# The head of a fused two-block transformer kernel: x loaded whole behind the first modulation chunk, two chunks multiplied as rounded and low parts, and row spreads done as transposes

**Profile.** One profiled execution on the slowest core, in us unless ns is written; L12 is line 12 of the kernel. 1 busy time (PEld: TensorE's weight loads), 2 busy tenths in 40 slices (PEclk: granted clock), 3 DMA queues, 4 the chain that ended last, 5 costly groups with the idle time before them and its releaser, 6 DMA issues. The chain is left out here.

```text
span 2433.8 us, 33823 instructions
## 1 busy us (share of the span) xinstructions
PE 2394.8 (98%) x12088; PEld 1995.5 (82%) x12088; DVE 1459.3 (60%) x2340; ACT 951.4 (39%) x1759; POOL 982.1 (40%) x776
## 2 busy tenths in 40 slices
PE   9999999999999999999999999999999999999998
PEld 4888888887888888888888888887877888888886
DVE  5865656476464446446454653445576666798878
ACT  4443434344133444434434520234243333444443
POOL 1323132222482222222222232311357666699785
PEclk9999999999999999999999999999999999999999
DMA  8513131223453221222122244211314444644442
GB/s 308 175 35 124 36 106 60 87 72 114 148 191 96 83 60 59 70 84 74 52 74 78 83 139 172 96 52 44 95 48 152 160 160 147 233 161 159 147 148 86
DMA packets 87144, 271.92 MB, mean 112 GB/s; under 512 B 10056, under 2 KB 10184, under 8 KB 82000
## 3 DMA queue, kind: packets, MB, share of 16 engines
q1 hardware_dynamic: 64560, 184.37, 22.7%
q10 hardware_dynamic: 22432, 85.60, 10.9%
HBM read 198.08 MB, written 58.23 MB: 105 GB/s over the span
## 5 line engine op out<-in xcount | busy, mean ns | idle before, releaser
L743 POOL CAST w_hi<-raw 128x1024 fp32r<-128x1024 f32 x112 | 120.5, 1076 | 1079.2 <-issue 369.7
L2999 PE MATMUL ps<-act_hi,w_hi 128*128 128x512 f32 x1248 | 499.0, 400 | 1.9 <-DVE act_lo L2641 1.1
L3001 PE MATMUL ps<-act_hi,w_lo 128*128 128x512 f32 x1248 | 488.5, 391 | 0.0
L3000 PE MATMUL ps<-act_lo,w_hi 128*128 128x512 f32 x1248 | 486.7, 390 | 0.0
L745 POOL TENSOR_TENSOR w_lo<-raw,w_hi 128x1024 fp32r<-128x1024 f32 x112 | 278.0, 2482 | 9.0
L3001 PEld LDWEIGHTS ps<-act_hi,w_lo 128*128 128x128 f32 x1248 | 234.2, 188 | 52.0
L2999 PEld LDWEIGHTS ps<-act_hi,w_hi 128*128 128x128 f32 x1248 | 234.6, 188 | 45.1 <-DVE act_lo L2641 1.5
L3000 PEld LDWEIGHTS ps<-act_lo,w_hi 128*128 128x128 f32 x1248 | 234.9, 188 | 40.6
L3015 PE MATMUL ps<-act_hi,w_hi 128*128 128x512 f32 x384 | 150.2, 391 | 1.6 <-POOL w_lo L745 1.2
L3017 PE MATMUL ps<-act_lo,w_hi 128*128 128x512 f32 x384 | 149.6, 390 | 0.0
L3019 PE MATMUL ps<-act_hi,w_lo 128*128 128x512 f32 x384 | 118.3, 389 | 0.0
(11 more groups left out here) (548 smaller groups left out, 5843.0 us busy)
## 6 DMA issues: line engine op xcount, KB each, us to landing
raw<-in_w_stream_dram SPq DMA_DIRECT2D x192, 512.0 KB, 3.6
x_own_f<-a_dram SPq DMA_DIRECT2D x32, 512.0 KB, 5.7
a_dram<-stage SPq DMA_DIRECT2D x18, 512.0 KB, 6.2
ada<-in_w_ada_dram SPq DMA_DIRECT2D x4, 2048.0 KB, 21.5
spill<-res ACTq DMA_DIRECT2D x16, 512.0 KB, 4.9
gate_dram<-gate_sb ACTq DMA_DIRECT2D x32, 256.0 KB, 2.0
stage<-spill ACTq DMA_DIRECT2D x16, 512.0 KB, 4.1
act_lo_f<-a_dram SPq DMA_DIRECT2D x16, 512.0 KB, 5.4
```

The lines of the kernel that those rows point to most:

```text
L743: nc.gpsimd.tensor_copy(w_hi[:, s, :, :], raw[:, s, :, :]).then_inc(S["w_hi"], 1)
L2999: nc.tensor.matmul(out, wh, xh, start=start, stop=False, skip_group_check=onto)
L3000: nc.tensor.matmul(out, wh, xl, start=False, stop=False, skip_group_check=onto)
L3001: return nc.tensor.matmul(out, wl, xh, start=False, stop=stop, skip_group_check=onto)
```

**Old kernel.**

- median of three runs: 2439.33 us (2436.28 to 2440.31)
- profiled execution, first to last instruction (no other time of it is given): 2433.8 us
- TensorE busy: 2394.8 us, 98%
- VectorE, ScalarE, GpSimd busy: 60%, 39%, 40%
- mean granted TensorE clock: 0.996 of 2.4 GHz
- stretch from the start to the last step of the first two tiles: 73.2 us

**Task.**

```python
def rmsnorm(x, g):
    y = xf * lax.rsqrt(jnp.mean(xf * xf, axis=-1, keepdims=True) + RMS_EPS)
    return y * g
def adaln(cond, w_ada, b_ada):
    m = jax.nn.silu(cond) @ w_ada + b_ada          # 1024 -> 3 * 1024
    return jnp.split(m, 3, axis=-1)
shift, scale, gate = adaln(c, w_ada, b_ada)
shift_c, scale_c, gate_c = adaln(c_ctx, w_ada, b_ada)
h = rmsnorm(x, norm_g) * (1 + scale[:, None]) + shift[:, None]
hc = rmsnorm(ctx, norm_g) * (1 + scale_c) + shift_c
q, k, v, za, u, bg, cg, zc = jnp.split(h @ w_in, SPLIT_POINTS, axis=-1)
```

**Change tried.** SP loads x whole behind chunk 0, then chunk 1, tiles 0 and 1, chunk 2, chunk 3; chunks 1 and 2 come in two halves with a semaphore each. Chunk 1 and chunk 3 are multiplied wholly in parts, chunk 2 wholly plain. A low part is written over the chunk itself (`ada_r` lies where `ada` lies). The low parts of chunk 1 are VectorE's, those of chunk 3 GpSimd's for the first two quarters and VectorE's for the last two. TensorE takes chunk 3 behind the steps k = 0 and 1 of both tiles. GpSimd's wait ahead of tile 0 goes. Three fillers stand ahead of the sums in place of one. Every spread becomes a transpose of the same operands. Two semaphores are given other names in place of new ones.

```diff
+        ada_r = alloc(st, "ada_r", [P, 4, KT, BANK], R)
-        ADA_OUT = [0, 1, 4, 5]
+        ADA_LOW = [ada_r[:, 1], ada_r[:, 2], ada_r[:, 0], ada_r[:, 3]]
+        ADA_OUT = [0, 1, 0, 5]
+        ADA_HALF = [None, "ada_half1", "ada_half2", None]
...
             def ada_load(n):
+                rows = w_ada[n].rearrange("p (k c) -> p k c", k=KT)
+                if ADA_HALF[n] is None:
+                    sp.dma_start(ADA_SLOT[n], rows).then_inc(S[ADA_IN[n]], 16)
+                else:
+                    sp.dma_start(ADA_SLOT[n][:, 0:4, :], rows[:, 0:4, :]).then_inc(S[ADA_IN[n]], 16)
+                    sp.dma_start(ADA_SLOT[n][:, 4:8, :], rows[:, 4:8, :]).then_inc(S[ADA_HALF[n]], 16)
             ada_load(0)
             sp.dma_start(res[:, 0:4, :], x_t[:, 0:4, :]).then_inc(S["x_in"], 16)
-            ada_load(1)
             sp.dma_start(res[:, 4:6, :], x_t[:, 4:6, :]).then_inc(S["kv_in"], 16)
             sp.dma_start(res[:, 6:8, :], x_t[:, 6:8, :]).then_inc(S["x_rest"], 16)
-            ada_load(2)
+            ada_load(1)
             tile_load(0)
             tile_load(1)
+            ada_load(2)
             ada_load(3)
...
-            pool.wait_ge(S["const_ready"], 5)
             split(0, 0, free=False)
             split(0, 1, free=False)
+            for j in range(2):
+                pool.wait_ge(S["c_sig"], 9 + 2 * j)
+                nc.gpsimd.tensor_tensor(ada_pair(ADA_LOW[3], j), ada_pair(ADA_SLOT[3], j), act_hi[:, 4 + j, :].bitcast(F),
+                                        ALU.subtract).then_inc(S["const_ready"], 1)
...
+            def ada_hi(n, j):
+                act.wait_ge(S["ada_half1" if n == 1 and j >= 2 else ADA_IN[n]], 16)
+                nc.scalar.activation(act_hi[:, j + (4 if n == 3 else 0), :], ada_pair(ADA_SLOT[n], j), ACT.Copy
+                                     ).then_inc(S["c_sig"], 1)
...
             for k in range(4, KT):
                 x0_square(k)
+            ada_hi(1, 0)
+            ada_hi(1, 1)
+            norm_rms("x0")
+            ada_hi(1, 2)
+            ada_hi(1, 3)
             ada_row(1)
-            norm_rms("x0")
-            ada_hi()
...
-            norm_hi("x0", {2: [lambda: ada_row(2)],
+            norm_hi("x0", {2: [lambda: ada_row(2)] + [lambda j=j: ada_hi(3, j) for j in (0, 2, 1, 3)],
...
             dve.drain().then_inc(S["acc_done"], 8)
+            ada_lo(1, 0)
+            ada_lo(1, 1)
+            norm_rstd("x0")
+            ada_lo(1, 2)
+            ada_lo(1, 3)
             modulation(0)
-            norm_rstd("x0")
-            ada_lo()
...
                 x_scaled(k + 1)
+                if k == 2:
+                    ada_lo(3, 2)
+                    ada_lo(3, 3)
                 x_low(k)
...
-                    last = nc.tensor.matmul(ps[:, b * BANK + t * P:b * BANK + (t + 1) * P],
-                                            rt[:, j:j + 1].to_broadcast([P, P]), ident, start=True, stop=True)
+                    last = nc.tensor.transpose(ps[:, b * BANK + t * P:b * BANK + (t + 1) * P],
+                                               rt[:, j:j + 1].to_broadcast([P, P]), ident)
...
+            def ada_parts(n, js):
+                out = ps[0:4, ADA_OUT[n] * BANK:(ADA_OUT[n] + 1) * BANK]
+                for j in js:
+                    pe.wait_ge(S["const_ready"], 4 + j if n == 1 else 11)
+                    for k in range(2 * j, 2 * j + 2):
+                        high = act_hi[:, j + (4 if n == 3 else 0), (k % 2) * BANK:(k % 2 + 1) * BANK]
+                        nc.tensor.matmul(out, cond4r[:, k, :], high, start=(k == 0), stop=False)
+                        last = nc.tensor.matmul(out, cond4r[:, k, :], ADA_LOW[n][:, k, :], start=False,
+                                                stop=(k == KT - 1))
+                return last
...
             clock_kept(3)
-            ada_plain(1, KT).then_inc(S["ada_used"], 1)
             turn_rows(0)
-            clock_kept(1)
+            clock_kept(3)
             sum_squares("x0")
+            ada_parts(1, range(0, 2))
+            spread("x0")
+            ada_parts(1, range(2, 4)).then_inc(S["ada_used"], 1)
             turn_rows(1)
-            spread("x0")
-            ada_plain(2, 4)
-            ada_parts()
-            ada_plain(3, KT).then_inc(S["ada_used"], 1)
+            ada_plain(2).then_inc(S["ada_used"], 1)
...
-            for k in range(4):
+            for k in range(2):
                 first_rows(0, [k])
+                if k == 0:
+                    pe.wait_ge(S["ada_rows"], 3)
                 first_rows(1, [k])
-                if k == 0:
-                    turn_rows(2)
-                    turn_rows(3)
+            ada_parts(3, range(4)).then_inc(S["ada_used"], 1)
+            turn_rows(2)
+            first_rows(0, [2])
+            turn_rows(3)
+            first_rows(1, [2])
+            first_rows(0, [3])
+            first_rows(1, [3])
             first_rows(0, range(4, 6))
```

More of the change, by code:

```diff
@@ L99 @@
 mq_split_lo kv_hi kv_lo kv_out kv_in x_rest mm_scores mm_max mm_probs mm_norm mm_pt mm_pt_hi mm_pt_lo mm_pv mm_out rstd_copied act_read
-a_relu a_sq kept_z kept_t set_in6 y_ready y_out
+a_relu a_sq kept_z kept_t ada_half1 y_ready ada_half2
 issued""".split()
@@ L111 @@
          "rstd_wide": ("mm_pt", 32), "y_scaled": ("mm_probs", 32),
[L112 removed]
+         "spread_again": ("mm_scores", 32), "set_in6": ("ada_half1", 16), "y_out": ("ada_half2", 16)}
 def program(nc, x_t, ctx_t, ctx_r, mem_t, cond_t, small, lam4, consts, rope, band_t, strip_t,
@@ L167, in program @@
         rs16 = alloc(st1, "rs16", [P, 2, NT])
+        st = ExitStack()
+        ada_r = alloc(st, "ada_r", [P, 4, KT, BANK], R)
+        st.close()
         st = ExitStack()
@@ L212, in program, with ada_pair @@
         ADA_SLOT = [ada[:, 1], ada[:, 2], ada[:, 0], ada[:, 3]]
-        ADA_OUT = [0, 1, 4, 5]
+        ADA_LOW = [ada_r[:, 1], ada_r[:, 2], ada_r[:, 0], ada_r[:, 3]]
+        ADA_OUT = [0, 1, 0, 5]
         ADA_IN = ["ada_in0", "ada_in1", "ada_in2", "strip_in"]
+        ADA_HALF = [None, "ada_half1", "ada_half2", None]
+        def ada_pair(buf, j):
+            return buf[:, 2 * j:2 * j + 2, :].rearrange("p k c -> p (k c)")
         gate_c = res[:, 0, :]
@@ L727, in _ @@
                     sp.dma_start(y_t[:, k, x], res[:, k, x]).then_inc(S["y_out"], 16)
-            sp.wait_ge(S["y_out"], 32 * KT)
+            sp.wait_ge(S["y_out"], LEFT["y_out"] + 32 * KT)
         @block.gpsimd
@@ L1942, in _, with ada_lo @@
                                     ).then_inc(S["c_sig"], 1)
[L1944 to L1950, removed]
+            def ada_lo(n, j):
+                dve.wait_ge(S["c_sig"], 5 + j if n == 1 else 10 + 2 * (j - 2))
+                nc.vector.tensor_tensor(ada_pair(ADA_LOW[n], j), ada_pair(ADA_SLOT[n], j),
+                                        act_hi[:, j + (4 if n == 3 else 0), :].bitcast(F), ALU.subtract
+                                        ).then_inc(S["const_ready"], 1)
             def modulation(h):
@@ L3052, in spread, with ada_plain @@
                     j = 8 * (r % 2) + t
-                    last = nc.tensor.matmul(ps[:, b * BANK + t * P:b * BANK + (t + 1) * P],
-                                            rt[:, j:j + 1].to_broadcast([P, P]), ident, start=True, stop=True)
+                    last = nc.tensor.transpose(ps[:, b * BANK + t * P:b * BANK + (t + 1) * P],
+                                               rt[:, j:j + 1].to_broadcast([P, P]), ident)
                 last.then_inc(S["rstd_spread"], 1)
-            def ada_plain(n, rows):
+            def ada_plain(n):
                 pe.wait_ge(S[ADA_IN[n]], 16)
-                for k in range(rows):
+                for k in range(KT):
+                    if k == 4 and ADA_HALF[n] is not None:
+                        pe.wait_ge(S[ADA_HALF[n]], 16)
                     last = nc.tensor.matmul(ps[0:4, ADA_OUT[n] * BANK:(ADA_OUT[n] + 1) * BANK], cond4[:, k, :], ADA_SLOT[n][:, k, :],
@@ L3795, in _ @@
                 j = KT * (NORM["x3"] % 2) + t
-                wide = nc.tensor.matmul(bank(5 + 2 * (t // 4), t % 4 * P, (t % 4 + 1) * P),
-                                        rt[:, j:j + 1].to_broadcast([P, P]), ident, start=True, stop=True)
+                wide = nc.tensor.transpose(bank(5 + 2 * (t // 4), t % 4 * P, (t % 4 + 1) * P),
+                                           rt[:, j:j + 1].to_broadcast([P, P]), ident)
             wide.then_inc(S["rstd_spread"], 1)
@@ L3832, in final_spread @@
                     j = 8 * (r % 2) + 4 * c + t
-                    last = nc.tensor.matmul(bank(b, t * P, (t + 1) * P), rt[:, j:j + 1].to_broadcast([P, P]), ident,
-                                            start=True, stop=True)
+                    last = nc.tensor.transpose(bank(b, t * P, (t + 1) * P), rt[:, j:j + 1].to_broadcast([P, P]), ident)
                 last.then_inc(S[sent], 1)
```

4 lines of the change are left out of this document (1 added, 3 removed).

**Forecast.** TensorE, busy 98% of the span, was taken to bound the kernel. Rows ending 4.2 us later less 1.3 from spreads gave +2.9 us on 2439.33: 2442.2 us, range 2435.8 to 2446.5.

**Outcome.** The edit hardly moved the run time (+0.23%).

The changed kernel takes 2443.25 us (median of nine runs, 2441.60 to 2445.40) beside 2437.76 for the kernel before (nine runs, 2436.28 to 2440.31): a ratio of 1.0023 [1.0015, 1.0032], slower by 5.5 us. The profiled execution has a span of 2439.8 us and took 2441.60, so 1.8 us lie around this span. A second profile of either kernel was taken later: 2436.8 us (its execution 2438.85) for the kernel before, 2444.2 (2446.02) for the changed one.

What follows compares the result with a forecast made beforehand.

Steps and rivals of the forecast that it cites:

- Taking turns whole: GpSimd casts or subtracts overlapping VectorE instructions of two SBUF operands: each waits for the other's whole instruction; argued from 3.40 us.
- then 3.7 us of parts: 57.4: Fourth chunk: TensorE idles from 50.4 to 53.7, then its matmuls in parts take 3.7 us, ending at 57.4.
- such a fall: A second clock fall in one of TensorE's two waits, 3.3 and 2.4 us; priced about like the clock's 1.9.
- GpSimd first: Rival, chance 0.2: at 27.0 GpSimd's cast starts before VectorE's low part; second chunk ends 2.4 us later, 2444.6 us.
- 2433.8 us, which lies 5.5 us under the median of 2439.33; I take what lies around the span as unchanged: Starting point: the profiled span of the kernel before, with 5.5 us around it kept, giving 2442.2 after the change.
- The sum's +2.9: Whole kernel: 4.2 us lost by the end of the first two tiles' rows, less 1.3 gained by spreads behind.
- together 1.3: Transposed spreads behind the head: x1 0.9, memory 0.2, x3 nothing, kernel's end 0.2; between 0.5 and 2.2 us.
- the terms of 0.9 and 0.2: Gains behind the head: x1's spread from 1.95 to 1.07 us, 0.9; the memory's, of 4 records, 0.2.
- the term of nothing: x3's spread: its gain goes into the 2.04 us wait for a low part made without it; nothing won.
- turns at no cost: Rival, chance 0.2: GpSimd and VectorE do not delay each other and the clock stays; rows end at 71.7, 2436.5 us.
- the work count: Rival, chance 0.05: the time falls by TensorE's work saved, 7.3 us less, to 2432.0.
- Transposes that leave the clock down: Rival, chance 0.1: x's spread as transposes does not restore the clock; third chunk starts at half clock, 1.9 us lost, 2444.1.

Runs made afterwards that it cites:

- the run with the later splits alone: Changed kernel with GpSimd waiting for the second chunk's four low parts before it splits tile 0: 2441.87 us, ratio 1.0019.
- Filling one gap alone: Changed kernel with nine unread products in place of three ahead of x's column sums: 2442.31 us, ratio 1.0024.
- Both together: Changed kernel with nine unread products ahead of x's sums and GpSimd's first split behind the second chunk's last low part: 2442.81 us, ratio 1.0022.

**Why the prediction was right, and where it was not.**

It forecast 2442.2 us and no change, on the slow side; the time is 2443.25 and within the range, and the ratio, 0.23%, lies just past the bound of 0.2%. The parts did not all come out.

*The head, in the order forecast.* The last add ends at 26.9 (forecast 27.0), the sums at half clock at 30.4 (30.2), the first pair of low parts at 30.2 (30.4), the second at 35.5 (36.2), the turn at 37.7 (37.9), the four half steps at 50.4 (50.4), and the fourth chunk's parts start at 53.2 (53.7). Taking turns whole, which was argued from one low part of 3.40 us, is what the profiles show. The Trainium skill, "SBUF — State Buffer", section "SBUF: two separate sides", states it as a lock on a shared pair of ports that whoever starts first keeps for the whole instruction, against VectorE instructions with two SBUF inputs; the 0.17 us instruction that took 2.32, and the two orders, agree with it.

*The term that was too small: "then 3.7 us of parts: 57.4".* The parts took 5.4 because the clock fell again in the wait ahead of them. The text kept such a fall for the range's top only; five of seven profiles have it. The rows end at 78.9 where the sum said 77.4, and with the fall taken away (three unread products) they end at 77.4.

*The rival that is no rival: GpSimd first, 0.2.* Its working holds: it put the last low part at 38.6 and 2444.6 us, and the second profile has it at 38.5. But it is not another way that the kernel could go: the same kernel goes either way from one execution to the next, since landing and last add fall together. Four of its first nine times are at 2445.05 to 2445.40, four at 2441.60 to 2442.15, and the median, 2443.25, is the one between; in the second series of eleven the groups are less clear (one at 2439.37, four at 2441.4 to 2442.0, six from 2443.4 to 2446.0). The forecast gave one order 0.45 and the other 0.2, where the executions are about evenly split and the median lies between the two. Its price of 2.4 us held at the turn (2.9 later, 0.7 of it the later start); the third fall of the clock, 1.7 us, came on top.

*The step that failed: "2433.8 us, which lies 5.5 us under the median of 2439.33; I take what lies around the span as unchanged".* In most runs 1.8 to 2.1 us lie around a span (at most 3.4), so the profiled execution was probably one of about 2435.6 to 2435.9, quicker than any of the three times shown, and the median of nine is 2437.76, not 2439.33. The sum's +2.9 was thus added to a start 1.6 us too high, while the change is +5.5, or 2.6 more. The two errors have opposite signs and leave 1.05 us: that the number came so close is in part luck. Between the profiles, the head with VectorE first is 5.6 us longer than before where the sum had 4.2, it is longer by 4.6 more with GpSimd first, and of the 1.3 gained behind it nothing shows.

*Spreads behind the head: "together 1.3".* Not settled by the times. From the rows' end to the last instruction the two profiles before take 2360.6 and 2363.3 us and the two after 2360.9 and 2360.8, and ten profiles whose code is the same behind the head take 2360.8 to 2364.5. Where two kernels differ in the spreads of x1 and the memory alone, one pair of traces gives 0.83 and 0.16 us, near the terms of 0.9 and 0.2; only the 0.16 is beyond what equal code differs by there. x3's wait stays 2.0, as forecast, but TensorE's waits of that kind sum to 3.3 in place of 2.3 in every profile with the transpose: its gain goes into a wait, as the term of nothing said. Against the kernel before, x1's gain goes into the longer wait for `mkv_out`.

*The other rivals.* No profile has turns at no cost, and the work count (2432.0) is the plainest miss: 5.5 us less of TensorE's work, 5.5 us more time. Transposes that leave the clock down did not matter in the changed kernel, where eight matmuls stand ahead of them and the clock is back by 34; in the run with the later splits alone it came back while the eight transposes ran (their 1.88 us, and 0.86 in the mean of 34 to 36). In the kernel with the transposes alone 1.4 of 2.4 us went to work at half clock behind the shorter spread, but the second profile of the kernel before had its clock down behind matmuls too.

**What to carry to other kernels.**

Before work is moved from the bounding engine to others, look at what these do at the same moment: here a low part on VectorE beside a split on GpSimd was no second pair of hands but a queue, and four on one engine were 2 us quicker than two on each. A wait on TensorE costs its length and can cost more by what runs at half clock behind it (1.6 us in five of seven profiles), and products that nobody reads can keep the clock up in a gap that cannot be closed: with nine of them ahead of the sums it stayed at 2.4 GHz to 32 us in four profiles of four, and with three it fell between 27 and 30 us in seven of seven. A step that starts earlier but at half clock gives part of its lead back. And where a landing and an instruction's end fall within some nanoseconds, price both orders, and expect a median between them.

**What the runs showed that was not expected.**

Taking turns had no regard for size: an instruction of 16 elements a partition took 2.32 us behind a subtract. Filling one gap alone (2442.31 us) or moving the splits alone (2441.87) left the time nearly where it was. Both together brought TensorE's turn forward by 1.75 us in the one profile, as if the half clock and the turns had covered each other, but the median (2442.81) did not follow. And equal code behind the head took 2360.8 to 2364.5 us in ten profiles, so one profile's difference of 3 us there says nothing yet.
